# The pooling stage of a hybrid trunk: VectorE reads u from PSUM and writes both parts of the pooled values

**Trace summary.** The page is one execution under the profiler, slowest core; times in us unless marked ns, Lnnn a source line. Parts: engine busy times, 40 slices in busy tenths (PEclk is TensorE's granted clock), DMA queues, the critical chain, the costliest instruction groups (busy, mean ns, idle before and its releaser), DMA issues.

```text
span 891.1 us, 12951 instructions; the slowest of 8 cores (884.5 to 891.1 us)
## 1 busy us (share of the span) xinstructions
PE 859.1 (96%) x4732; PEld 737.5 (83%) x4732; DVE 624.9 (70%) x1120; ACT 514.9 (58%) x771; POOL 282.3 (32%) x334
## 2 busy tenths in 40 slices
PE   5899999999999999999999999999999997999996
PEld 4678888777888888888887989888898987999884
DVE  4769988457976657876769669748855925666565
ACT  6576556467655676655655664665456434444474
POOL 2547861001210001220136428715952860000001
PEclk9999999999999999999999999999999998999999
DMA  8864437874446565453463643583464343576652
GB/s 256 253 205 149 166 118 240 245 272 149 170 154 234 175 222 173 148 177 120 144 202 112 244 132 119 163 274 95 143 237 130 119 144 117 151 270 184 191 180 76
DMA packets 50895, 157.14 MB, mean 176 GB/s; under 512 B 4848, under 2 KB 13456, under 8 KB 50832
## 3 DMA queue, kind: packets, MB, share of 16 engines
q1 hardware_dynamic: 48480, 148.94, 51.2%
q10 hardware_dynamic: 2352, 7.37, 2.8%
HBM read 144.72 MB, written 11.57 MB: 175 GB/s over the span
## 4 chain that ended last, share of the span: by engine, by line
PE 77%; DMA 7%; DVE 6%; ACT 6%; issue 3%; SPq 0%; ACTq 0%; DVEq 0%
PE bank L1420 23%; PE bank L1422 22%; PE bank L1421 22%; PE bank L1565 3%; DMA lo_scratch<-w_lo 3%; DMA xrows<-in_x 2%; DMA w_again<-in_units 2%; ACT w_hi L786 1%; PE bank L1626 1%; PE bank L1599 1%; DVE conv_out L1180 1%; DVE m L1250 1%; ACT junk L769 1%; PE bank L1519 1%; PE bank L1520 1%
## 5 line engine op out<-in xcount | busy, mean ns | idle before, releaser
L1420 PE MATMUL bank<-h_hi,w_hi 128*128 128x512 f32 (+2 forms) x920 | 337.7, 367 | 8.7 <-ACT conv_out L875 2.8
L1422 PE MATMUL bank<-h_hi,w_lo 128*128 128x512 f32 (+2 forms) x920 | 330.7, 359 | 0.0
L1421 PE MATMUL bank<-h_lo,w_hi 128*128 128x512 f32 (+2 forms) x920 | 330.1, 359 | 0.0
L740 POOL TENSOR_TENSOR w_lo<-w_raw,w_hi 128x256 fp32r<-128x256 f32 x272 | 234.3, 894 | 215.9 <-ACT w_hi L786 215.7
L1420 PEld LDWEIGHTS bank<-h_hi,w_hi 128*128 128x128 f32 x920 | 175.3, 190 | 33.9 <-ACT conv_out L875 4.2
L1422 PEld LDWEIGHTS bank<-h_hi,w_lo 128*128 128x128 f32 x920 | 175.1, 190 | 25.9
L1421 PEld LDWEIGHTS bank<-h_lo,w_hi 128*128 128x128 f32 x920 | 175.4, 191 | 22.8
L1180 DVE SCALAR_TENSOR_TENSOR conv_out<-cbuf,par,conv_out 128x512 f32<-128x512 f32 x160 | 127.6, 798 | 72.5 <-ACT conv_out L875 67.4
L786 ACT ACTIVATE w_hi<-w_raw 128x1024 fp32r<-128x1024 f32 x114 | 119.9, 1057 | 70.1 <-DMA w_raw<-in_units 69.7
L749 POOL TENSOR_TENSOR h_lo<-xch,h_hi 128x256 fp32r<-128x256 f32 x48 | 42.7, 908 | 236.0 <-ACT h_hi L821 236.0
L881 ACT ACTIVATE conv_out<-conv_out,par 128x512 f32<-128x512 f32 x80 | 57.7, 722 | 80.2 <-DVE conv_out L1184 80.1
(11 more groups left out here) (236 smaller groups left out, 1290.1 us busy)
## 6 DMA issues: line engine op xcount, KB each, us to landing
w_raw<-in_units SPq DMA_DIRECT2D x114, 512.0 KB, 4.3
w_again<-in_units SPq DMA_DIRECT2D x60, 512.0 KB, 3.7
w_lo<-lo_scratch SPq DMA_DIRECT2D x60, 512.0 KB, 5.0
lo_scratch<-w_lo SPq DMA_DIRECT2D x20, 512.0 KB, 5.6
xch<-in_x_channels SPq DMA_DIRECT2D x12, 512.0 KB, 9.9
xrows<-in_x ACTq DMA_DIRECT2D x12, 512.0 KB, 7.2
m<-acs_scratch SPq DMA_DIRECT2D x8, 512.0 KB, 7.7
xin<-in_x SPq DMA_DIRECT2D x4, 512.0 KB, 7.0
```

Source lines behind the costliest of these rows:

```text
L740: last = pool.tensor_tensor(w_lo[s][:, part], w_raw[s][:, part], w_hi[s][:, part].bitcast(F32), ALU.subtract)
L1420: pe.matmul(dst, lh, rh, start=start, stop=False)
L1421: pe.matmul(dst, lh, rl, start=False, stop=False)
L1422: return pe.matmul(dst, ll, rh, start=False, stop=stop)
```

**Old kernel.**

- median of 3 runs: 894.66 us
- the profiled execution: 892.83 us
- its span on the slowest core (core 0): 891.1 us
- spans of the 8 cores: 884.5 to 891.1 us
- TensorE (PE) busy: 859.1 us, 96%
- VectorE (DVE) busy: 624.9 us, 70%
- ScalarE (ACT) busy: 514.9 us, 58%
- GpSimd (POOL) busy: 282.3 us, 32%
- chain that ended last: PE, DMA, DVE, ACT: 77%, 7%, 6%, 6%
- pooled halves of all groups, first and last scan: 504.2 us and 746.0 us

**Computes.**

```python
def causal_multiscale_pool(u, mix_w, mix_b, scale):
    ug = u.reshape(bsz, seqlen, POOL_GROUPS, POOL_GROUP_DIM)
    csum = jnp.cumsum(ug.astype(jnp.float32), axis=1)
    ...
    for gi, w in enumerate(POOL_WINDOWS):            # (2, 4, 8, 16)
        cs = csum[:, :, gi]
        lag = jnp.pad(cs, ((0, 0), (w, 0), (0, 0)))[:, :seqlen]
        means.append((cs - lag) / jnp.minimum(pos, float(w))[None, :, None])
    pooled = jnp.stack(means, axis=2).astype(u.dtype) - ug
    mixed = jnp.einsum("bsgc,gcd->bsgd", pooled, mix_w).reshape(bsz, seqlen, D_POOL) + mix_b
    return mixed * scale
...
    y_b = causal_multiscale_pool(u, pool_mix_w[i], pool_mix_b[i], pool_scale[i]) * jax.nn.silu(z_pool)
```

**Patch.** ScalarE no longer copies u out of PSUM into `ubuf`, and the two buffers are gone. The scan and the three steps that need u read the PSUM bank; the scan's second operand, which its operation doesn't use, is a column of ones broadcast. VectorE also writes the high part `pl_hi`, which ScalarE did. The bank of u is now given back by `pf_full`, the last step that reads u, and no longer by `u_full`, the copy.

```diff
--- before.py
+++ after.py
@@ -387,9 +387,8 @@
         acs_rows = sb("acs_rows", [HEADS, OWN], at=late_at)
 
         u_at = late_at + 8 * KB
-        ubuf = [sb(f"ubuf{j}", [P, WIDE], at=u_at + 4 * j * WIDE) for j in range(PT)]
-        cs = sb("cs", [P, WIDE], at=u_at + 4 * PT * WIDE)
-        pf = sb("pf", [P, OWN], at=u_at + 4 * (PT + 1) * WIDE)
+        cs = sb("cs", [P, WIDE], at=u_at)
+        pf = sb("pf", [P, OWN], at=u_at + 4 * WIDE)
         parts_at = base[0]
         pl_hi = sb("pl_hi", [P, PT, OWN], F32R)
         pl_lo = sb("pl_lo", [P, PT, OWN], F32R)
@@ -499,7 +498,6 @@
         seg_exp = sig("seg_exp", stages("seg_exp"))
         z_silu = sig("z_silu", GC_EVENTS)
         zp_full = sig("zp_full", GJ)
-        u_full = sig("u_full", GJ)
         pl_hi_done = sig("pl_hi_done", GJ)
         mx_hi_done = sig("mx_hi_done", GS)
         yb_hi_done = sig("yb_hi_done", GS)
@@ -631,7 +629,7 @@
                 if t != "B":
                     return xdd_full, args
                 return (bt_full, args) if b == LAST else (bt_lo_done, (b, g))
-            return {"project": cbuf_full, "zp": zp_full, "u": u_full, "a": a_added, "ga": gate_a,
+            return {"project": cbuf_full, "zp": zp_full, "u": pf_full, "a": a_added, "ga": gate_a,
                     "gb": gate_b, "cb": cbs_full, "y_diag": y_read}[kind], args
 
         N_CONSTS = 8
@@ -945,17 +943,6 @@
                     act.wait_ge(unit_done.sem, unit_done.at("zp", g, j))
                     act.activation(zps[:, g * PT + j], bank[BANK["zp", g, j]][:, 0:OWN], ACT.Silu)\
                         .then_inc(zp_full.sem, 1)
-                elif kind == "pool":
-                    g, j = args
-                    act.wait_ge(unit_done.sem, unit_done.at("u", g, j))
-                    if g:
-                        act.wait_ge(pooled.sem, pooled.at(g - 1, j))
-                    act.activation(ubuf[j][:], bank[BANK["u", g, j]][:, 0:WIDE], ACT.Copy)\
-                        .then_inc(u_full.sem, 1)
-                    if g and j == 0:
-                        act.wait_ge(mix_psum.sem, mix_psum.at(g - 1))
-                    act.wait_ge(pf_full.sem, pf_full.at(g, j))
-                    act.activation(pl_hi[:, j], pf[:], ACT.Copy).then_inc(pl_hi_done.sem, 1)
                 elif kind == "mix_load":
                     g, = args
                     if g:
@@ -1304,21 +1291,22 @@
 
                 elif kind == "pool":
                     g, j = args
-                    u, w = ubuf[j], 2 << g
-                    dve.wait_ge(u_full.sem, u_full.at(g, j))
-                    link(dve.tensor_tensor_scan(cs[:], u[:], u[:], 0.0, ALU.add, ALU.bypass))
+                    u, w = bank[BANK["u", g, j]], 2 << g
+                    dve.wait_ge(unit_done.sem, unit_done.at("u", g, j))
+                    link(dve.tensor_tensor_scan(cs[:], u[:, 0:WIDE], ones[:, 0:1].to_broadcast([P, WIDE]), 0.0, ALU.add, ALU.bypass))
                     if (g, j) != GJ[0]:
-                        before = GJ[GJ.index((g, j)) - 1]
-                        dve.wait_ge(pl_hi_done.sem, pl_hi_done.at(*before))
-                        dve.wait_ge(pooled.sem, pooled.at(*before))
+                        dve.wait_ge(pooled.sem, pooled.at(*GJ[GJ.index((g, j)) - 1]))
                     link(dve.tensor_tensor(pf[:], cs[:, HALO:WIDE], cs[:, HALO - w:WIDE - w], ALU.subtract))
                     dve.scalar_tensor_tensor(pf[:, HALO:OWN], pf[:, HALO:OWN], 1.0 / w, u[:, 2 * HALO:WIDE],
                                              ALU.mult, ALU.subtract)
                     link(dve.tensor_tensor(pf[:, 0:HALO], pf[:, 0:HALO], inv16[:, g], ALU.mult))
                     dve.tensor_tensor(pf[:, 0:HALO], pf[:, 0:HALO], u[:, HALO:2 * HALO], ALU.subtract)\
                         .then_inc(pf_full.sem, 1)
+                    dve.wait_ge(pf_full.sem, pf_full.at(g, j))
+                    if g and j == 0:
+                        dve.wait_ge(mix_psum.sem, mix_psum.at(g - 1))
+                    dve.tensor_copy(pl_hi[:, j], pf[:]).then_inc(pl_hi_done.sem, 1)
                     dve.wait_ge(pl_hi_done.sem, pl_hi_done.at(g, j))
-                    dve.wait_ge(pf_full.sem, pf_full.at(g, j))
                     dve.tensor_tensor(pl_lo[:, j], pf[:], pl_hi[:, j].bitcast(F32), ALU.subtract)\
                         .then_inc(pooled.sem, 1)
                 elif kind == "mix_split":
```

**After the run.** Change in run time: -0.36%.

The changed kernel took 889.9 us (median of 15 runs) against 893.51 us for the kernel before (15 runs beside them). The ratio is 0.9964, with a 95% interval of 0.9953 to 0.9974: faster by 3.2 us, which is what the ratio takes off 893.5 us. Runs disturbed by a lower clock on one die are left out of it.

What follows compares the result with a forecast made beforehand. TensorE, busy 96% of the span, was taken to bound the kernel. Terms of -0.65 (last group), +0.9 (first) and -0.5 (second) summed to about -0.2 us, no change: 894.5 us, range 890.5 to 898.5.

Steps and rivals of the forecast that it cites:

- its idle time in the pooling: Four stretches of pooling: TensorE idle about 7 us, the most that freeing ScalarE can give.
- a wait that it put into the first group: First group, `project B`: waits 1.85 us for the last step on pf; with half given back, 0.9 us lost.
- Second and third group: Pooling of groups two and three: the second wins its wait of 0.5 us, the third nothing.
- The wait of 2.15 us for the bank of `ga 0`: Last group: `ga 0` began at 739.73, the last step on pf ended at 741.88, so TensorE waits 2.15 us.
- forecast to shrink by 0.65 us: Last group: `gb 0` starts near 747.4, `ga 1` at 750.45 instead of 751.10 as its own wait is gone: 0.65 us won.
- The way to slower that the prediction feared most: PSUM reads lengthen scan and steps, late bank costs TensorE about 2 us in all four groups: near 901 us; slower, chance 0.15.

**Why the prediction was wrong.**

The prediction said 894.5 us, no change, in a range of 890.5 to 898.5. Measured were 889.9 us against 893.51 us, a ratio of 0.9964 (0.9953 to 0.9974): 0.4% faster, and 0.6 us below the range. It had named the right bounds: TensorE sets the time, its idle time in the pooling was some 7 us, and the later release of the banks would take back part of what ScalarE's freedom gives. Two steps failed: a wait that it put into the first group never came, and in the last group it had no term for TensorE's clock.

Here u is the input of the pooling, pf its result, and the high part is pf rounded to fp32r. Behind a group's two units of u (`u 0` and `u 1`) TensorE goes on with `project B`, `project C` and `project x0` of the next group, or behind the last group with `ga 0`, `gb 0` and `ga 1`. These units take turns in two PSUM banks, and each waits until the unit two turns before it has been read.

**Main cause of the outcome.** ScalarE no longer stands still for the pooled values. With that part alone, the high part on VectorE and the copy of u still on ScalarE, the kernel took 886.25 us against 893.18: the last group fell from 33.0 to 27.2 us and the first from 39.8 to 38.6. On top of that the other part, u read from PSUM, takes about half of it back, because the bank is given back some 3 us later (2.8 us in the last group): the whole change took 889.9 us, with 30.6 us in the last group. That other part alone, with ScalarE still waiting, took 890.64 us: it gets the first group's 1.3 us too, and in the last group 32.2 us. From the first group to the end, in the mean of the cores, the high part alone saves 7.4 us, u from PSUM alone 2.4 us, and both together 4.4 us. Where `ga 0` and `gb 0` got two other banks, so that no wait for a bank was left there, the last group still took 28.3 us with ScalarE's waits and 26.0 us without them: its standing still then delayed the high parts of weights.

**First group: the step that failed.** The prediction took 507.85, where pf was done before, as the time when pf would be done, and `project B` at 506.00 would then wait 1.85 us; with 0.94 us back it made that 0.9 us lost. In fact `project B` did not wait, and the group won 1.3 us: the whole wait of 0.94 us before `project x0` is gone, and counted from matmul start to matmul start it had cost 1.2 us. From the end of `u 0` to the last step on pf it was about 5.3 us before (502.58 to 507.85), and 2.4 us after (504.79 to 507.20). Two things had stretched it. The copy had stood behind other work of ScalarE until 503.83, so that the scan began 1.66 us behind the end of `u 0`. And the steps had taken 1.2 us longer while GpSimd was at work: the scan 1.09 us, the large step 0.83 us, against 0.72 and 0.40 when u lies in PSUM. A time that another engine's queue has set must not be carried into a kernel in which that queue is gone. The error is 2.2 us (+0.9 against -1.3).

**Second and third group.** 0.5 us to be won and nothing: 0.4 and 0.1 measured. Right.

**Last group: the waits as forecast, the clock left out.** The wait of 2.15 us for the bank of `ga 0` came (2.04 us, for pf). The distance from the end of `u 1` to the start of `ga 1` was forecast to shrink by 0.65 us. On five cores it went from 11.4 (739.73 to 751.10) to 10.3 us (740.27 to 750.59), so by 1.1, mostly because VectorE got to the weight unit ahead of the second half 0.9 us earlier and not 0.6. But the group as a whole won 2.5 us in the mean of the cores. The rest, 1.4 us, is the clock, which the prediction did not have as a term. In the kernel before TensorE fell to half clock in or behind the waits of 2.44 and 2.76 us, for 6.8 us on four cores and for 3.4 us on the other four, and ran its matmuls at 0.21 instead of 0.12 us. On seven cores most of this fell behind the start of `ga 1`, where nothing waits any more, and cost 1.3 to 2.8 us; on the eighth it fell ahead of the wait of `ga 1`, which was shorter by 1.5 us, and cost 0.1 us. So the group took 31.2 to 33.9 us. In the changed kernel all cores had 3.4 us of half clock. On five of eight it fell where TensorE would have waited for pf anyway, so the group took 30.0 us there, and on the other three it fell into `gb 0`, behind the last wait, and the group took 31.5 us. With the high part alone moved, one wait of 1.5 us was left, the clock stayed full, and all eight cores were within 0.02 us of one another.

The way to slower that the prediction feared most did not come: the scan took 0.71 to 0.72 us from PSUM and the large step 0.40 us, no longer than the 0.72 and 0.41 us from SBUF at their shortest.

The granted clock was 0.50 or 1.00 in the stretches between its changes, that is 1.2 or 2.4 GHz. The Trainium skill, page "TensorE: Matmul & The Clock Gate", section "What's actually happening", names these two states and says that the default is the throttled one, which activity lifts. The trace agrees on the two levels; which of them is the default, no run here shows. The Trainium skill, page "TensorE: Matmul & The Clock Gate", section "Wait — 56ns, not 53.3ns?", puts the distance of two matmuls at half clock at their columns over 1.2 GHz, an estimate of 213 ns for 256 columns; the trace agrees with 0.21 us.

**The gain and its size.** The stretches by which the two kernels differ sum to 4.4 us in the mean of the cores, 2.5 + 1.3 + 0.4 + 0.1 and 0.1 to 0.2 elsewhere; the ratio gives 3.2 us, with an interval of 2.3 to 4.2, and the two medians differ by 3.6. No run shows where the difference goes. The slowest core sets the time, and the part ahead of the pooling, which the change does not touch, differed by up to 8 us between cores. Of the 4.6 us from 894.5 to 889.9, 1.1 us was that the kernel before took 893.51 in the larger set of runs and not 894.66; that the result fell just outside the range, and not just inside it, hangs on this.

**What to carry to other kernels.**

When an engine waits in the middle of its list for a short step of another, the price is not in the wait but in what stands behind it: here table loads, weight splits and copies that free banks. Moving a 0.4 us cast (eight of them in all) to the engine that makes the data was worth 7 us (886.25 against 893.18), though that engine was the busier one. A copy out of PSUM that looks like waste may be what gives the bank back early; with two banks in turns, ask when the last reader is done, not how many readers there are. And where TensorE has waits like these, count the half clock behind them as well. Here it came with waits of 2.44 and 2.76 us (the kernel before) and of 2.04 and 0.5 us (the changed one), but not behind a single one of 1.5 us, and it cost up to 2.8 us, or nothing where a wait that would have come anyway took it up.

**What the runs showed of the hardware.**

VectorE's steps that read u from SBUF were stretched in many cases when GpSimd was at work, and in none when it was idle; those that read it from PSUM never were. The tile of pf in the kernel before (duration in ns: least, median, most), and in the changed one:

```profile
L1314 DVE TENSOR_TENSOR pf<-cs x8: 424/426/781, 505.4 to 746.8; 128x256 f32<-128x256 f32 x8
L1315 DVE SCALAR_TENSOR_TENSOR pf<-pf,ubuf x8: 407/409/832, 506.2 to 747.2; 128x240 f32<-128x240 f32 x8
```

```profile
L1299 DVE TENSOR_TENSOR pf<-cs x8: 424/425/818, 505.6 to 746.4; 128x256 f32<-128x256 f32 x8
L1300 DVE SCALAR_TENSOR_TENSOR pf<-pf,bank x8: 403/403/404, 506.1 to 746.9; 128x240 f32<-128x240 f32 x8
L1308 DVE CAST pl_hi<-pf x8: 293/295/579, 507.2 to 747.6; 128x256 fp32r<-128x256 f32 x8
```

The large step took 407 to 832 ns with both operands in SBUF and 403 to 404 ns with one in PSUM, while the one on cs alone, both operands in SBUF in either kernel, still has an 818. The scan took 717 to 1087 ns from SBUF and 710 to 724 ns from PSUM. In the timelines of all eight cores of the changed kernel GpSimd was at work during 24 of the 64 large steps, and each of these took 0.40 or 0.41 us; in the kernel before it was 23 of 64, and they took 0.82 or 0.83 us, against 0.41 for the rest. The Trainium skill, page "SBUF — State Buffer", section "SBUF: two separate sides", says that VectorE with two SBUF inputs and GpSimd lock each other out of a shared port pair for a whole instruction. The trace agrees, also in that the stretch is gone once one of the two operands is in PSUM. The cast, with one SBUF input, was stretched as well (579 ns). The same section names operations in a two-port mode beside those with two inputs; which mode the cast ran in, no run here shows. On the time this had no effect: with u in SBUF and only the high part moved, the first group took 38.6 us, as with u in PSUM.
